# Mixer A's convolution in float32: one product per tap in place of three of bfloat16 parts

## The chip, the cores and the metric

One Trainium2 chip, all 8 cores. Every core runs the same program on its own data, and no core talks to another. The metric is the time of one execution on the device in microseconds, that of the slowest core. Cores 0 to 3 each take one latent sample (2048 tokens), cores 4 to 7 eight context sequences of 256 tokens each (2048 tokens as well).

## The reference

A backbone of two layers. Each layer normalises its input and projects it once; four token mixers work on the projection; their outputs are weighted by gates, summed and projected, and a feed-forward block follows. The change touches mixer A alone, a convolution of 31 taps along the sequence (for the latent samples along rows of 64 tokens), separately for each of 256 channels:

```python
u = a_val * jax.nn.sigmoid(a_gate)
u = along_grid(lambda t: depthwise_conv(t, p["conv_a_w"]), u, rows, vertical=False) + p["conv_a_b"]
y_a = jax.nn.silu(layernorm(u, p["ln_a_g"], p["ln_a_b"])) @ p["w_out_a"]
```

All inputs are float32.

## The kernel before

**The work of a layer.** The normalised input stands in SBUF as 8 chunks of 128 features by 2048 tokens, bfloat16; a projection is 8 products of 128x128 by 512 tokens into one PSUM bank (`pe_z`, L783). The four mixers run first, then the gates (`pe_gates`), the output projection (`pe_wo`) and the feed-forward block (`pe_ffn`). The mixers' part is a pipeline written out by hand: mixer B (a recurrence) has 16 jobs a layer, and in step s five of them are in work at different stages. `pe_step`, `act_step`, `dve_step`, `pool_step` list each engine's instructions for a step in a fixed order; an engine does them strictly in that order, and semaphores make it wait for the others.

**Where mixer A stands.** Each step has three places (i = 0, 1, 2) in which the other mixers' work is filled in (`pe_fill`, `act_fill`, `dve_fill`, `pool_fill`). Mixer A's slot is n = 3s + i - 3 (`a_slot`). Slots 0 to 7 project and stage one unit each: a chunk ch of 128 channels (chunk 1 first) and a quarter g of the tokens. Slots 5 and 9 copy the halos of chunk 1 and of chunk 0 (on GpSimd), slot 12 prepares the table of filter weights (`A_TAB`), and from slot 15 on every second slot multiplies one of 8 convolution units v (`pe_a_conv`); the weight blocks of a unit are built one slot earlier, the result leaves PSUM one slot later, and sums for the layer norm follow.

**How the convolution is done.** For a channel, its 2048 tokens are cut into 128 blocks of 16; the tokens of a block become 16 partitions, and 8 channels together fill the 128 partitions. A 31-tap filter then reaches over three neighbouring blocks (d = 0, 1, 2), and each is one product with a 128x128 weight block that is zero but for a 16x16 piece for each channel. One group is 8 channels, 128 output columns; four groups make a unit, and 8 units a layer. To keep float32's precision with bfloat16 products, both sides are split: x = hi + lo, and each tap block needs hi*hi, hi*lo and lo*hi, so 9 products a group.

**The path of the data.**
- `act_a_sig` (L1225): ScalarE's sigmoid of the gate half from its PSUM bank into `ug`; `dve_a_u` (L1476) multiplies by the value half, into `ug`. The projection's two PSUM banks come free with these (`bank_free`: "asig" and "au").
- `act_a_hi` (L1232): ScalarE writes the rounded part into `stg`, tokens in blocks (`by_phase`, `stage`); `dve_a_lo` (L1484): VectorE writes the rest. In place i of the next slot, ahead of that slot's own unit.
- `pool_a_halo` (L1971, L1973): at the borders between blocks, four strided copies with masks for each chunk, two of the high and two of the low part.
- `sp_a_in`: SyncE stores `stg` of the chunk into DRAM (`ub`, L2099), loads the float32 weight table into `tabf` (L2103, with chunk 0), and loads the chunk back into `pu` with the tokens of a block on 16 partitions (L2109, 16 transfers of 96 KB).
- slot 12: ScalarE casts `tabf` into the high half of `tab` (L1282), VectorE subtracts for the low half (L1601). On VectorE this stands ahead of the step's `k_t` (L1632), on ScalarE ahead of the step's two exponentials (L1323, L1329).
- `a_build` (L1496): VectorE spreads a group's 16-column pieces over the 8 channels: 768 elements, 6 blocks (3 high, 3 low), into one of 5 buffers `wg`.
- `pe_a_conv` (L978): waits for the loads, for the evacuation of the unit before, and for each group's build. Unit v uses chunk 1 while v < 4.
- `dve_a_evac` (L1508), `act_a_sums` (L1242), `pe_a_stat` (L989), `dve_a_sum` (L1518, L1520): bias, squares and sums over the channels.

**Around it on the path.** GpSimd's `pool_tables` (L1920 to L1934) and `pool_keys` (L1949) make the decay tables and keys of a job from ScalarE's exponential `e` (L1323); TensorE transposes the keys (L877) before its next projection. VectorE's `em` (L1646), `PT` (L1662), `qp` (L1670), `qt` (L1674) follow in each step. GpSimd also issues the weight loads (L602); one waits for the last unit of the convolution.

## Time and profile before

| | |
|---|---|
| time, median of 3 runs (us) | 2577.4 |
| lowest of the runs | 2575.76 |
| span of the profiled execution, slowest core (its own time is not listed beside it) | 2581.4 |
| spans of the 8 cores | 2566.8 to 2581.4 |
| busy, of the span: TensorE / VectorE / ScalarE / GpSimd | 84% / 46% / 30% / 31% |
| products of the convolution (L978), busy | 576, 48.0 us |
| stage of layer 0's mixers | about 60 to 420 us |

One of the three runs (2840.2) was disturbed and is not compared. A span runs from the first to the last instruction on a core. Busy time of TensorE counts products whose ends are modelled, each with a tail of some 0.2 us in which the next is already running; how far apart products stand is read from a group's time divided by its count. Idle time is put down to what ended it. TensorE's clock has two levels, 1.2 and 2.4 GHz, and the profile gives the mean share that was granted.

### The profile page before, as it was taken

The page shows a single profiled execution, that of the slowest core. Times are in us where ns is not written, and L with a number is a line of the kernel's source. Part 1 is how long each engine was busy: PE and PEld are TensorE (multiplying, and loading weights), DVE is VectorE, ACT ScalarE, POOL GpSimd, SP SyncE. Part 2 cuts the span into 40 slices and gives each one's busy share as a digit, 9 for nine tenths or more (in the row PEclk, how much of TensorE's full clock was granted, in tenths as well). Part 3 has the DMA queues.
Part 4 walks back from the last instruction along what each step waited for, and adds up shares of the span by engine and source line. Part 5 has one row for each costly group of instructions (what it writes and reads, how often), then busy time and mean ns, then how long its engine had stood idle before and what let it go on. Part 6 is the DMA issues. An engine that isn't in the chain of part 4 may idle for free.

```text
span 2581.4 us, 35713 instructions; the slowest of 8 cores (2566.8 to 2581.4 us)
## 1 busy us (share of the span) xinstructions
PE 2169.1 (84%) x12400; PEld 1015.7 (39%) x12400; DVE 1193.9 (46%) x1624; ACT 766.5 (30%) x1123; POOL 790.6 (31%) x817
## 2 busy tenths in 40 slices
PE   1575766788999899999987665688799989999997
PEld 0233432333444344444434343233344434444443
DVE  1447865676335412322364687457733452232225
ACT  1455644222222311011144554332222241101111
POOL 2444331376443300000144534116744330000011
PEclk9787878999999999999998887899999999999999
DMA  9216362213112243112251724231311312312224
GB/s 211 63 42 126 55 120 37 39 33 98 33 34 82 41 88 56 31 35 48 72 140 20 148 47 93 61 51 33 98 34 31 85 26 40 54 25 34 44 34 131
DMA packets 63839, 166.09 MB, mean 64 GB/s; under 512 B 31280, under 2 KB 40240, under 8 KB 53936
## 3 DMA queue, kind: packets, MB, share of 16 engines
q0 software_dynamic: 18544, 95.82, 22.1%
q1 hardware_dynamic: 45120, 67.98, 9.3%
q8 instruction: 103, 1.69, 0.3%
q14 instruction: 72, 0.59, 0.1%
HBM read 230.24 MB, written 29.36 MB: 101 GB/s over the span
## 4 chain that ended last, share of the span: by engine, by line
PE 67%; DVE 13%; issue 8%; DMA 4%; ACT 4%; POOL 3%; SPq 1%; DVEq 1%; ACTq 0%; POOLq 0%
PE ps L783 44%; PE ps L1166 12%; PE ps L1124 4%; PE ps L1106 3%; DMA wp<-wt 2%; DVE wk L1743 2%; DVE wg L1496 1%; PE ps L680 1%; DVE ntmp L762 1%; PE ps L862 1%; PE ps L978 1%; DMA tncm<-tb 1%; DVE PT L1662 1%; SPq L2120 1%; DVE wk L1751 1%
## 5 line engine op out<-in xcount | busy, mean ns | idle before, releaser
L783 PE MATMUL ps<-h,wp 128*128 128x512 bf16 x6272 | 1480.6, 392 | 185.9 <-DVE qt L1674 43.7
L783 PEld LDWEIGHTS ps<-h,wp 128*128 128x128 bf16 x6272 | 618.2, 100 | 973.7 <-issue 303.4
L1894 DVE TENSOR_TENSOR act<-ps,sil 128x512 bf16<-128x512 f32 x176 | 121.3, 691 | 483.1 <-PE ps L783 473.8
L602 POOL DMA_DIRECT2D wp<-wt x120 | 66.2, 552 | 851.4 <-PE ps L783 629.3
L1166 PE MATMUL ps<-act,wp 128*128 128x512 bf16 x1408 | 305.5, 379 | 4.1 <-DVE act L1894 4.1
L1428 ACT ACTIVATE sil<-ps 128x512 f32<-128x512 f32 x176 | 104.6, 597 | 643.3 <-PE ps L783 643.2
L1416 ACT ACTIVATE sg<-ps 128x512 f32<-128x512 f32 x256 | 152.9, 597 | 439.0 <-PE ps L783 311.5
L1832 DVE SCALAR_TENSOR_TENSOR x<-ps,mod,x 128x512 f32<-128x512 f32 x192 | 144.0, 750 | 242.4 <-PE ps L1166 194.9
L1166 PEld LDWEIGHTS ps<-act,wp 128*128 128x128 bf16 x1408 | 137.4, 98 | 171.2 <-issue 5.9
L1812 POOL TENSOR_TENSOR mt<-mt,pr 128x512 f32<-128x512 f32 x96 | 138.0, 1437 | 162.6 <-DVE pr L1787 161.7
L1787 DVE TENSOR_TENSOR pr<-ps,sg 128x512 f32<-128x512 f32 x128 | 88.2, 689 | 142.4 <-ACT sg L1416 74.7
L662 POOL TENSOR_TENSOR sq<-x 128x512 bf16<-128x512 f32 x80 | 92.0, 1167 | 141.1 <-DVE x L1832 91.1
L1124 PE MATMUL ps<-merged,wp 128*128 128x512 bf16 x512 | 111.8, 379 | 3.1 <-DVE pr L1789 3.1
L762 DVE TENSOR_TENSOR ntmp<-x,rstd 128x512 f32<-128x512 f32 x128 | 93.5, 766 | 40.1 <-ACT rstd L714 34.2
L1812 POOL TENSOR_TENSOR macc<-macc,pr 128x512 f32<-128x512 f32 x32 | 74.4, 2326 | 72.3 <-DVE pr L1787 71.1
L1920 POOL COPY T<-e 128x16 f32<-128x16 f32 x32 | 10.9, 341 | 260.5 <-ACT e L1323 251.8
L1812 POOL TENSOR_TENSOR merged<-mt,pr 128x512 bf16<-128x512 f32 x48 | 68.3, 1423 | 41.5 <-DVE pr L1789 39.7
L1789 DVE SCALAR_TENSOR_TENSOR pr<-ps,cpk_sb,sg 128x512 f32<-128x512 f32 x64 | 47.6, 744 | 63.9 <-POOL mt L1812 57.2
L1124 PEld LDWEIGHTS ps<-merged,wp 128*128 128x128 bf16 x512 | 50.0, 98 | 63.9 <-issue 4.0
L1949 POOL TENSOR_TENSOR keys<-em,T 128x384 bf16<-128x384 f32 (+2 forms) x96 | 73.2, 787 | 3.5 <-DVE em L1646 3.5
L818 PE MATMUL ps<-cs_bf,wp 128*128 128x1 bf16 x768 | 23.1, 164 | 51.5 <-DMA wp<-wt 41.5
L978 PE MATMUL ps<-pu,wg 128*128 128x128 bf16 x576 | 48.0, 250 | 21.2 <-DVE wg L1496 21.0
(145 smaller groups left out, 2094.3 us busy)
## 6 DMA issues: line engine op xcount, KB each, us to landing
...
```

The costliest lines, as they stand in the source:

```text
L662: eng.e.tensor_tensor(out=K.sq[kc][:], in0=xin, in1=xin, op=ALU.mult).then_inc(*S["sq_" + how].up((tag, g, kc)))
L762: dve.e.tensor_tensor(out=K.tmp[i % NTMP][:], in0=K.x[:, g, kc, :], in1=K.rstd[g % 2][:], op=ALU.mult).then_inc(*S["nt"].up((tag, g, kc)))
L783: i = K.pe.e.matmul(K.ps[bank][:], lhsT=wt[:, off + kc * step:off + kc * step + 128], rhs=K.h[:, kc, GS[g]], start=(kc == 0), stop=(kc == ...
L1106: i = pe.e.matmul(K.ps[yb][:], lhsT=w, rhs=outs[j][:, c, GS[g]], start=(c == 0), stop=(c == 1))
L1124: i = pe.e.matmul(K.ps[u % 4][:], lhsT=wt[:, o:o + 128], rhs=K.merged[:, m, GS[g]], start=(m == 0), stop=(m == KC - 1))
L1166: i = pe.e.matmul(K.ps[u % 4][:], lhsT=wt[:, o:o + 128], rhs=K.ffa[:, jj, GS[g]], start=(jj == 0), stop=(jj == 10))
L1416: act.e.activation(out=K.sg[n % 2][:], in_=K.ps[2 * (n % 3) + 1][:], func=AF.Sigmoid).then_inc(*S["sg"].up((l, m, g, j)))
L1428: act.e.activation(out=K.sil[u % 2][:], in_=K.ps[2 * (u % 2)][:], func=AF.Silu).then_inc(*S["fsil"].up((l, hf, jj, g)))
L1787: dve.e.tensor_tensor(out=dst, in0=yb[:], in1=K.sg[n % 2][:], op=ALU.mult).then_inc(*S["prod"].up(key))
L1812: gp.e.tensor_tensor(out=acc_out, in0=acc, in1=pr, op=ALU.add).then_inc(*S["gadd"].up((l, m, g, j)))
L1832: dve.e.scalar_tensor_tensor(out=K.x[:, g, n, :], in0=K.ps[u % 4][:], scalar=K.mod[:, l, c0 + n:c0 + n + 1], in1=K.x[:, g, n, :], op0=ALU. ...
L1894: dve.e.tensor_tensor(out=K.ffa[:, jj, GS[g]], in0=K.ps[2 * (u % 2) + 1][:], in1=K.sil[u % 2][:], op=ALU.mult).then_inc(*S["fact"].up((l, ...
```

## The change

High and low parts go; what is staged, copied, loaded and multiplied is float32.

- `dve_a_u` writes the product of value and gate straight from PSUM into `stg`, in blocks; `act_a_hi` and `dve_a_lo` are gone. ScalarE's sigmoid now waits for "au" of two units earlier.
- `stg`, `ub`, `pu`, `wg` and `tab` keep their bytes: half as many elements of twice the size. `pool_a_halo` does two copies for a chunk in place of four, and `sp_a_in` issues 8 loads of twice the bytes in place of 16.
- The weight table is loaded into `tab` itself; the cast and the subtraction of slot 12 are gone.
- `a_build` writes 384 float32 elements (3 blocks) in place of 768 bfloat16 ones. `chan`, its second operand, stays bfloat16.
- `pe_a_conv` does 3 float32 products a group in place of 9: 192 in two layers in place of 576.

```diff
@@ -371,7 +371,7 @@
-    K.ub_d = nc.dram_tensor("ub", [2, 128, 6144], BF16, kind="Internal").ap()
+    K.ub_d = nc.dram_tensor("ub", [2, 128, 3072], F32, kind="Internal").ap()
@@ -405,7 +405,7 @@
-    K.wg = [A.tile(f"wg{i}", [128, 768], BF16) for i in range(NWG)]
+    K.wg = [A.tile(f"wg{i}", [128, 384]) for i in range(NWG)]
@@ -422,7 +422,7 @@
-    K.pu = A.tile("pu", [128, 2, 2, 16, 192], BF16)
+    K.pu = A.tile("pu", [128, 2, 16, 192])
@@ -467,12 +467,10 @@
-    K.stg = A.tile("stg", [128, 2, 2, 16, 192], BF16)
-    A.cur = mix
-    K.tabf = A.tile("tabf", [128, 1536])
+    K.stg = A.tile("stg", [128, 2, 16, 192])
     A.cur = mix
     K.acc = A.tile("acc", [128, 32, 128])
-    K.tab = A.tile("tab", [128, 32, 2, 48], BF16)
+    K.tab = A.tile("tab", [128, 32, 48])
@@ -963,7 +961,7 @@
 def pe_a_conv(K, l, v):
     pe, S = K.pe, K.S
-    pe.wait_ge(S[f"uld{1 if v < 4 else 0}"], (l, 15))
+    pe.wait_ge(S[f"uld{1 if v < 4 else 0}"], (l, 7))
@@ -974,9 +972,8 @@
-            for t, (wh, uh) in enumerate(((0, 0), (0, 1), (1, 0))):
-                i = pe.e.matmul(out, lhsT=K.wg[w % NWG][:, (wh * 3 + d) * 128:(wh * 3 + d) * 128 + 128],
-                                rhs=apx(K.pu[:, 1 - ch, uh, gi, d:d + 1], [[6, 32], [1, 4]]), start=(d == 0 and t == 0), stop=(d == 2 and t == 2))
+            i = pe.e.matmul(out, lhsT=K.wg[w % NWG][:, d * 128:d * 128 + 128],
+                            rhs=apx(K.pu[:, 1 - ch, gi, d:d + 1], [[6, 32], [1, 4]]), start=(d == 0), stop=(d == 2))
@@ -1211,9 +1208,9 @@
-def stage(K, ch, hl, g):
-    return apx(K.stg[:, ch, hl, 0, 48 * g + 1:48 * g + 2], [[192, 16], [6, 8], [1, 4]])
+def stage(K, ch, g):
+    return apx(K.stg[:, ch, 0, 48 * g + 1:48 * g + 2], [[192, 16], [6, 8], [1, 4]])
@@ -1221,15 +1218,8 @@
-        act.wait_ge(S["aulo"], (l, j - 2))
+        act.wait_ge(S["au"], (l, j - 2))
     act.e.activation(out=K.ug[j % 2][:], in_=K.ps[K.bank[("AG", l, j)]][:], func=AF.Sigmoid).then_inc(*S["asig"].up((l, j)))
-def act_a_hi(K, l, j):
-    act, S = K.act, K.S
-    ch, g = A_UNITS[j]
-    act.wait_ge(S["au"], (l, j))
-    act.e.activation(out=stage(K, ch, 0, g), in_=by_phase(K.ug[j % 2]), func=AF.Copy).then_inc(*S["auhi"].up((l, j)))
@@ -1273,13 +1263,8 @@
 def act_fill(K, l, s, i):
     act, S = K.act, K.S
     n = a_slot(s, i)
-    if 0 < n <= 8:
-        act_a_hi(K, l, n - 1)
     if 0 <= n < 8:
         act_a_sig(K, l, n)
-    if n == A_TAB:
-        act.wait_ge(S["tabd"], l)
-        act.e.activation(out=K.tab[:, :, 0, :], in_=K.tabf[:].rearrange("p (a b) -> p a b", b=48), func=AF.Copy).then_inc(*S["tabh"].up(l))
@@ -1471,30 +1456,22 @@
 def dve_a_u(K, l, j):
     dve, S = K.dve, K.S
+    ch, g = A_UNITS[j]
     dve.wait_ge(S["zav"], (l, j))
     dve.wait_ge(S["asig"], (l, j))
-    dve.e.tensor_tensor(out=K.ug[j % 2][:], in0=K.ps[K.bank[("AV", l, j)]][:], in1=K.ug[j % 2][:], op=ALU.mult).then_inc(*S["au"].up((l, j)))
-def dve_a_lo(K, l, j):
-    dve, S = K.dve, K.S
-    ch, g = A_UNITS[j]
-    dve.wait_ge(S["au"], (l, j))
-    dve.wait_ge(S["auhi"], (l, j))
-    dve.e.tensor_tensor(out=stage(K, ch, 1, g), in0=by_phase(K.ug[j % 2]), in1=stage(K, ch, 0, g), op=ALU.subtract).then_inc(*S["aulo"].up((l, j)))
+    dve.e.tensor_tensor(out=stage(K, ch, g), in0=by_phase(K.ps[K.bank[("AV", l, j)]]), in1=by_phase(K.ug[j % 2]), op=ALU.mult).then_inc(*S["au"].up((l, j)))
 def a_build(K, eng, sig, l, w):
     S = K.S
     ch, gi = a_group(w // 4, w % 4)
-    eng.wait_ge(S["tabl"], l)
-    eng.wait_ge(S["tabh"], l)
+    eng.wait_ge(S["tabd"], l)
     eng.wait_ge(S["zav"], (l, 7))
     if w >= NWG:
         eng.wait_ge(S["cmm"], (l, w - NWG))
-    eng.e.tensor_tensor(out=K.wg[w % NWG][:].rearrange("p (a b c) -> p a b c", b=8, c=16), in0=apx(K.tab[:, 16 * ch + gi, 0, 0:1], [[16, 6], [0, 8], [1, 16]]),
-                        in1=apx(K.chan[:, 0:1], [[0, 6], [1, 8], [0, 16]]), op=ALU.mult).then_inc(*S[sig].up((l, w)))
+    eng.e.tensor_tensor(out=K.wg[w % NWG][:].rearrange("p (a b c) -> p a b c", b=8, c=16), in0=apx(K.tab[:, 16 * ch + gi, 0:1], [[16, 3], [0, 8], [1, 16]]),
+                        in1=apx(K.chan[:, 0:1], [[0, 3], [1, 8], [0, 16]]), op=ALU.mult).then_inc(*S[sig].up((l, w)))
...
@@ -1591,14 +1567,8 @@
-    if 0 < n <= 8:
-        dve_a_lo(K, l, n - 1)
     if 0 <= n < 8:
         dve_a_u(K, l, n)
-    if n == A_TAB:
-        K.dve.wait_ge(S["tabd"], l)
-        K.dve.wait_ge(S["tabh"], l)
-        K.dve.e.tensor_tensor(out=K.tab[:, :, 1, :], in0=K.tabf[:].rearrange("p (a b) -> p a b", b=48), in1=K.tab[:, :, 0, :], op=ALU.subtract).then_inc(*S["tabl"].up(l))
@@ -1963,15 +1933,13 @@
 def pool_a_halo(K, l, ch):
     gp, S = K.gp, K.S
-    gp.wait_ge(S["auhi"], (l, 3 if ch else 7))
-    gp.wait_ge(S["aulo"], (l, 3 if ch else 7))
+    gp.wait_ge(S["au"], (l, 3 if ch else 7))
     gp.wait_ge(S["apad"], l)
-    for hl in range(2):
-        u = K.stg[:, ch, hl, 0, :]
-        gp.e.tensor_tensor(out=apx(u[:, 6:7], [[192, 16], [6, 31]]), in0=apx(u[:, 4:5], [[192, 16], [6, 31]]), in1=apx(mp(K, "FL"), [[0, 16], [1, 31]]),
-                           op=ALU.mult).then_inc(*S["halo"].up((l, ch)))
-        gp.e.tensor_tensor(out=apx(u[:, 5:6], [[192, 16], [6, 31]]), in0=apx(u[:, 7:8], [[192, 16], [6, 31]]), in1=apx(mp(K, "FR"), [[0, 16], [1, 31]]),
-                           op=ALU.mult).then_inc(*S["halo"].up((l, ch)))
+    u = K.stg[:, ch, 0, :]
+    gp.e.tensor_tensor(out=apx(u[:, 6:7], [[192, 16], [6, 31]]), in0=apx(u[:, 4:5], [[192, 16], [6, 31]]), in1=apx(mp(K, "FL"), [[0, 16], [1, 31]]),
+                       op=ALU.mult).then_inc(*S["halo"].up((l, ch)))
+    gp.e.tensor_tensor(out=apx(u[:, 5:6], [[192, 16], [6, 31]]), in0=apx(u[:, 7:8], [[192, 16], [6, 31]]), in1=apx(mp(K, "FR"), [[0, 16], [1, 31]]),
+                       op=ALU.mult).then_inc(*S["halo"].up((l, ch)))
...
@@ -2096,17 +2064,16 @@
-    sp.e.dma_start(out=K.ub_d[ch], in_=K.stg[:, ch].rearrange("p a b c -> p (a b c)")).then_inc(*S[f"ust{ch}"].up(l))
+    sp.e.dma_start(out=K.ub_d[ch], in_=K.stg[:, ch].rearrange("p a b -> p (a b)")).then_inc(*S[f"ust{ch}"].up(l))
     sp.wait_ge(S[f"ust{ch}"], l)
     if ch == 0:
         sp.wait_ge(S["ust1"], l)
-        sp.e.dma_start(out=K.tabf[:], in_=K.cat_d[l]).then_inc(*S["tabd"].up(l))
+        sp.e.dma_start(out=K.tab[:].rearrange("p a b -> p (a b)"), in_=K.cat_d[l]).then_inc(*S["tabd"].up(l))
     diag_free(K, sp, l)
-    sp.wait_ge(S["aulo"], (l, 3 if ch else 7))
-    for i in range(16):
-        hl, c = divmod(i, 8)
-        src = bass.AP(K.ub_d.tensor, K.ub_d[ch, c:c + 1, hl * 3072:hl * 3072 + 1].offset, [[192, 16], [8 * 6144, 16], [1, 192]])
-        sp.e.dma_start(out=K.pu[16 * c:16 * c + 16, 1 - ch, hl], in_=src).then_inc(*S[f"uld{ch}"].up((l, i)))
+    sp.wait_ge(S["au"], (l, 3 if ch else 7))
+    for c in range(8):
+        src = bass.AP(K.ub_d.tensor, K.ub_d[ch, c:c + 1, 0:1].offset, [[192, 16], [8 * 3072, 16], [1, 192]])
+        sp.e.dma_start(out=K.pu[16 * c:16 * c + 16, 1 - ch], in_=src).then_inc(*S[f"uld{ch}"].up((l, c)))
```

Left out: the names of the signals that go, the wait for "tabl" in `dve_a_evac`, and the stage's two zero columns, now 32 elements in place of 64.

On VectorE the change moves this in the step of slot 12 of layer 0 (`tab` is the weight table, `k_t` the forget factor of a job, `ring` the states; the numbers behind the names are buffers). Before:

```order
L1440 TENSOR_TENSOR mod<-ps,cpk_sb 128x4
L1601 TENSOR_TENSOR tab<-tabf,tab 128x32x48
L1632 TENSOR_SCALAR k_t_164<-sg_t_136,omn,omlt 128x512
L1638 TENSOR_TENSOR o_acc<-o_acc,ps 128x512
L1468 SCALAR_TENSOR_TENSOR ring_123<-ring_123,dec_127,ps 128x64 x4
L1646 TENSOR_TENSOR em_163<-em_163,k_t_109 128x512
```

and now:

```order
L1425 TENSOR_TENSOR mod<-ps,cpk_sb 128x4
L1602 TENSOR_SCALAR k_t_163<-sg_t_136,omn,omlt 128x512
L1608 TENSOR_TENSOR o_acc<-o_acc,ps 128x512
L1453 SCALAR_TENSOR_TENSOR ring_123<-ring_123,dec_127,ps 128x64 x4
L1616 TENSOR_TENSOR em_162<-em_162,k_t_109 128x512
```

The 1536-element subtraction ahead of `k_t` is gone, and nothing takes its place. On GpSimd, between the keys of one job and the decay tables `T` of the next in layer 0 (slot 9, the halo of chunk 0), before:

```order
L1949 TENSOR_TENSOR keys_116<-em_163,T_124 128x4x32
L602 DMA wp_72<-wt 128x4096
L1971 TENSOR_TENSOR stg<-stg,mpk_sb 128x16x31
L1973 TENSOR_TENSOR stg<-stg,mpk_sb 128x16x31
L1971 TENSOR_TENSOR stg<-stg,mpk_sb 128x16x31
L1973 TENSOR_TENSOR stg<-stg,mpk_sb 128x16x31
L1920 COPY T_125<-e_1_111 128x16
```

and now:

```order
L1919 TENSOR_TENSOR keys_116<-em_162,T_124 128x4x32
L600 DMA wp_72<-wt 128x4096
L1939 TENSOR_TENSOR stg<-stg,mpk_sb 128x16x31
L1941 TENSOR_TENSOR stg<-stg,mpk_sb 128x16x31
L1890 COPY T_125<-e_1_111 128x16
```

Two of the four copies that stand ahead of the tables are gone. On TensorE each group's row of products stands where it did, with 3 in place of 9.

## Rows read from the trace of the kernel before

**Rows 1.** Spans of the cores (us, mean granted TensorE clock), slowest

```profile
core 6: 2581.4 us, clock 0.943
```

**Rows 2.** The page's part 4: chain that ended last, shares of the span by engine

```profile
PE 67%; DVE 13%; issue 8%; DMA 4%; ACT 4%; POOL 3%; SPq 1%; DVEq 1%; ACTq 0%; POOLq 0%
```

**Rows 3.** Windows: us, busy us of PE, PEld, DVE, ACT, POOL, TensorE clock, DMA

```profile
240.00:300.00 60.00, 42.53 (x528) 27.82 (x526) 48.75 (x76) 36.43 (x50) 18.71 (x32) 0.90 0.30 51
300.00:360.00 60.00, 38.34 (x479) 24.36 (x478) 45.98 (x79) 29.56 (x45) 27.02 (x44) 0.78 0.40 63
```

**Rows 4.** Tile wg: duration ns min/median/max, first and last start us

```profile
L978 PEld LDWEIGHTS ps<-pu,wg x576: 95/97/152, 241.6 to 1565.8; 128*128 128x128 bf16 x192
...
L1496 DVE TENSOR_TENSOR wg<-tab,cbf_sb x64: 923/950/960, 238.7 to 1563.8; 128x768 bf16<-128x768 bf16 x64
```

**Rows 5.** Chain in order of time, 204 to 206 us (start, us, what)

```profile
204.45 0.70 DVE ug L1476
...
205.24 1.10 ACT stg L1232
```

**Rows 6.** Timeline, 207 to 222 us (start, us, engine, line, what [idle before <-releaser])

```profile
207.62 2.14 POOL L1971 TENSOR_TENSOR stg<-stg,mpk_sb 128x496 bf16<-128x496 bf16 x1 [6.04 <-DVE stg L1484]
...
208.60 0.63 ACT L1323 ACTIVATE e<-sg_t 128x512 f32<-128x512 f32 x1
...
215.08 0.32 POOL L1920 COPY T<-e 128x16 f32<-128x16 f32 x1
...
216.77 1.07 POOL L1934 TENSOR_TENSOR e1t<-e,T 128x512 f32<-128x512 f32 x1
...
221.63 0.59 PE L877 MATMUL pst<-cbf_sb,keys 128*128 128x128 bf16 x4 [11.17 <-POOL keys L1949]
```

**Rows 7.** Tile stg: duration ns min/median/max, both layers

```profile
L1484 DVE TENSOR_TENSOR stg<-ug,stg x16: 1004/1032/2259, 157.7 to 1441.9; 128x512 bf16<-128x512 f32 x16
L1971 POOL TENSOR_TENSOR stg<-stg,mpk_sb x8: 1911/2186/2779, 181.0 to 1446.7; 128x496 bf16<-128x496 bf16 x8
```

**Rows 8.** Chain: eight 512-column products at the lower and at the full clock

```profile
237.82 3.59 PE ps L783 x8
...
258.96 1.74 PE ps L783 x8
```

**Rows 9.** Timeline of convolution units 0, 1, 3, 6 and 7 of layer 0

```profile
241.61 2.34 PE L978 MATMUL ps<-pu,wg 128*128 128x128 bf16 x36
...
254.83 3.91 PE L978 MATMUL ps<-pu,wg 128*128 128x128 bf16 x36 [6.04 <-DVE wg L1496]
...
276.83 3.56 DVE L1496 TENSOR_TENSOR wg<-tab,cbf_sb 128x768 bf16<-128x768 bf16 x4
...
280.54 0.70 PE L978 MATMUL ps<-pu,wg 128*128 128x128 bf16 x9 [0.17 <-DVE wg L1496]
...
317.36 3.43 PE L978 MATMUL ps<-pu,wg 128*128 128x128 bf16 x36
...
326.70 3.79 PE L978 MATMUL ps<-pu,wg 128*128 128x128 bf16 x36 [2.57 <-DVE wg L1496]
```

**Rows 10.** Timeline around the table's two parts, 227 to 234 us

```profile
227.00 1.48 ACT L1282 ACTIVATE tab<-tabf 128x1536 bf16<-128x1536 f32 x1
...
228.58 1.76 DVE L1601 TENSOR_TENSOR tab<-tabf,tab 128x1536 bf16<-128x1536 f32 x1 [2.10 <-ACT tab L1282]
...
230.33 0.61 ACT L1329 ACTIVATE em<-sg_t 128x512 f32<-128x512 f32 x1
...
232.65 1.17 DVE L1646 TENSOR_TENSOR em<-em,k_t 128x512 f32<-128x512 f32 x1
```

**Rows 11.** Tile mom: small float32 operations of VectorE

```profile
L1518 DVE TENSOR_TENSOR mom<-mom,ps x14: 389/411/422, 280.3 to 1578.2; 128x256 f32<-128x256 f32 x14
...
L1528 DVE TENSOR_TENSOR msq<-mom x2: 292/292/293, 343.6 to 1579.2; 128x128 f32<-128x128 f32 x2
```

**Rows 12.** Timeline: TensorE ahead of unit 6

```profile
316.51 0.99 PE L818 MATMUL ps<-cs_bf,wp 128*128 128x1 bf16 x32 [5.01 <-DVE mom L1518]
```

5 lines of the change are left out of this document (2 added, 3 removed).

## Prediction

> **What bounds the kernel now.** I read the spans of the cores first: the eight lie within 15 us, and core 6 is the slowest [rows 1]; its trace is the one read here. Its span is 2581.4 us, the median of the runs 2577.4, so the profiled execution is some 4 us above the median by its span alone; what lies around the span does not show, and I subtract what I find from both alike. The chain that ended last gives TensorE 67% of the span [rows 2], most of it the large products of the gates and of the feed-forward part. The convolution of mixer A does not lie there. So I read the stretches next: in layer 0 it is staged up to about 216 us and multiplied from 241 to 331 us, and there no engine is full [rows 3]. From 240 to 300 VectorE is busy 48.8 of 60 us and TensorE 42.5, and TensorE's granted clock moves between its two levels (the means of 0.90 and 0.78 are a mix of 1.2 and 2.4 GHz): the end is set by a relay of ScalarE, VectorE, GpSimd and TensorE, one hand-over after the other. Layer 1 runs the same program again, with the same operations at the same lengths (64 builds in all, the last at 1563.8 us [rows 4]). What the change is worth has to be read from this relay, leg by leg.
>
> **Leg 1: the last staged unit and the halo copies, about -5.0 us a layer.** Before, after the last VectorE product (0.70) come ScalarE's high part (1.10), VectorE's low part (1.03) and then four halo operations of GpSimd, from 207.62 to its copy at 215.08 [rows 5 to 7]. GpSimd's decay tables of the next job stand behind them in its queue, and TensorE waits 11.2 us for the keys that follow [rows 6]. Now one VectorE operation writes the stage from PSUM directly, and two halo operations remain. That operation, strided on both sides and reading PSUM, is in no row: below it is bounded by the contiguous 0.70, above by twice the median of the present strided subtraction, 2.06; I take that median, 1.03 [rows 7]. A halo operation in float32 is bounded below by the 128x512 float32 product of the decay (1.07) and above by the longest halo row (2.78); I take the present 2.15, since it handles as many elements [rows 7]. So the tables could start at 204.45 + 1.03 + 0.1 + 2 x 2.15 = 209.9 in place of 215.1: -5.2, and with float32 halos at their lower bound ScalarE's exponential, which ends at 209.2, would be next, -5.8. TensorE, released by GpSimd's keys at 221.63, would go on at 216.4. I take -5.0. The other seven staged units of a layer (their ScalarE and VectorE parts, 1.08 and 1.03 each) lie beside TensorE's projections or behind qt, and the first chunk's halo stands in GpSimd's queue ahead of tables that wait for ScalarE's exponential; I count nothing for them. A projection bank comes free 0.3 us later, since the strided product takes longer; TensorE fills the other bank in between (1.74 us for eight products [rows 8]), so this is hidden, and costs 8 x 0.3 = 2.4 us a layer if that cover were gone. SyncE issues 8 loads a chunk in place of 16, the same bytes in half as many pieces; TensorE never waited for them (it waits for builds [rows 9]), so nothing comes of it.
>
> **Leg 2: the table, about -3.0 us a layer.** ScalarE's cast (1.48) stands ahead of its exponentials, and VectorE waits 2.10 for the cast and works 1.76 on the low part ahead of k [rows 10]. Both go; the load lands in the final place. VectorE could do k when the cast started, 3 us earlier; what is late next is the exponential of the negative sum (now 230.33 to 230.94, then 1.5 earlier), which feeds the product at 232.65 [rows 10]. That could start at 229.5: -3.1. I take -3.0, with 1.5 (ScalarE alone sets it) and 3.9 (both VectorE pieces) as ends.
>
> **Leg 3: building the weight blocks, about -5.6 us a layer.** 32 builds of 768 elements a layer, 0.95 each, four in 3.56, so one every 0.88 [rows 4, 9]. Now 384 float32 elements. The rows of 128 and of 256 float32 elements (0.292 and 0.411) give 0.93 ns an element [rows 11]; 384 then take 0.53, and one stands every 0.48: -0.4 each, -1.6 for four. If the two zero strides and the mixed types cost extra, the old time per element holds, 0.48 again. On the path lie three sets of four whole: the ones before units 2, 5 and 6 of the convolution, where TensorE or VectorE's next step waits for the small sum that stands behind the builds (5.01 us ahead of unit 6 [rows 12]): 3 x 1.6 = 4.8. For units 1 and 7 TensorE waits for the first build only, 2 x 0.4. Unit 0's builds end while TensorE still projects: 0. Units 3 and 4 run at the pace of the builds and are in leg 4. If every set were on the path, it would be 12.8.
>
> **Leg 4: the products, about +6.7 us a layer.** A unit is four groups; before it is 36 products of 128 columns, 2.34 us at the full clock and 3.91 at the lower level, which the clock had reached after an idle of 6 us [rows 9]. That is 0.06 and 0.107 a product. Now it is 12 float32 products of 128 columns, and no row shows one. The lowest end is that of a bfloat16 product, 0.06. The upper end is four passes over the array, each with a weight load of 0.097 [rows 4] in line with it: 4 x (0.06 + 0.097) = 0.62 at the full clock, 4 x (0.107 + 0.097) = 0.82 at the lower. Four times as wide data is in the rows as a bfloat16 product of 512 columns: eight in 1.74 us at the full clock, 3.59 at the lower one, 0.22 and 0.43 to 0.45 each [rows 8]. I take that row as the nearest, with a little for a load that is not covered: 0.25 and 0.47. In float32 the work of a unit is then 12 x 0.25 + 0.2 for the last to come out = 3.2 (+0.9), at the lower clock 5.8 (+1.9). Unit by unit: 0, 2 and 5 at the full clock +0.9 each; 1 at the lower one +1.9; 6 and 7, which took 3.43 and 3.79 in part at the lower one, +1.4 and +1.8. Units 3 and 4 took 4.41 from the first build to the last product, with the products of 0.70 a group waiting for the builds [rows 9]; now 0.55 + 0.1 + 4 x 0.75 + 0.2 = 3.85, -0.55 each. In sum 2.7 + 1.9 + 1.4 + 1.8 - 1.1 = +6.7. A unit is on the path because TensorE's projection of the next job, or the output that VectorE waits for, stands behind it in TensorE's order. By the page FP8 and Floating Point Precision of the Trainium skill (TensorE Precision Notes), true float32 takes four passes, high and low parts against each other; the sum by that alone is the one of 0.22 a product, 3.7 us a layer less than mine.
>
> **The sum.** -5.0 - 3.0 - 5.6 + 6.7 = -6.9 us a layer, -13.8 for two. 2581.4 - 13.8 = 2567.6 for the profiled span, and 2577.4 - 14 = 2563 us for the median. What the gate and feed-forward stages do is untouched.
>
> **Rival 1: the weight loads stand in line (slower).** Place: between the products of each unit. If two loads of 0.097 a product are not covered, it takes 0.22 + 0.19 = 0.41 at the full clock and 0.43 + 0.19 = 0.62 at the lower. Units 0, 2, 5: +2.8 each, 1: +3.7, 3 and 4: 0.65 + 4 x 1.23 + 0.2 = 5.8 against 4.4, +1.4 each, 6: +3.3, 7: +3.7; 21.9 a layer against gains of 13.6, +8.3, two layers +17: 2594 us. Between 0.25 and 0.41 a layer's cost grows by 15.2, so it decides from 0.32 us a product on; slower by over 2% it gets from 0.59. For it: at 0.06 a product the loads of 0.097 already overlap each other, so covers are thin. Against it: a float32 product streams four times as long, and a load of the present length fits behind it. No row here shows it.
>
> **Rival 2: the gains are hidden.** If the relay of legs 1 and 2 is held by another hand-over (ScalarE's table loads and exponentials are never far behind), only about 6 us of the 13.6 remain against the 6.7 of the products: 2577 us. For it: ScalarE's exponential would be the next at 209.2 and 229.0. Against it: in front of TensorE's 11.2 us wait stands GpSimd alone, and its copy at 215.08 comes 6 us after that exponential [rows 6].
>
> **Rival 3: more than that.** If VectorE sets the pace throughout 240 to 340 us (48.8 of 60 busy), six or more sets of builds count (-9.6), legs 1 and 2 give 5.8 and 3.9, and the products take 0.22 (+3.0 by the same unit sums): -16.3 a layer, 2545 us. That the change does not do what it says (a float32 product that runs as one pass of 0.06) belongs here: units of 1 us instead of 2.3 to 3.9, some 15 us a layer below my leg 4, 2533 us.
>
> **How the numbers follow.** My forecast 0.52, rival 1 0.20 (with its tail beyond 0.41), rival 2 0.15, rival 3 0.13, 0.03 of it for the single pass. 2563 us is the likeliest. The range 2540 to 2600 reaches past rival 1 and takes in rival 3's first form; outside remain the single pass and a product above some 0.44. By 2% (about 52 us, near what a measurement of this kernel can tell from no change) all cases are the same: faster by more than that needs the single pass and everything on the path, 0.03; slower by more needs 0.59 us a product, 0.04; within 2% 0.93.
>
> **What would show it.** In the profile after: float32 products on `pu` and `wg` at 0.25 (0.47) apart; above 0.32 leg 4 is wrong, and the time is at or above the old one. Builds of 0.53, stage products of 1.03, halo operations of 2.15. TensorE's 11.2 us wait for the keys shorter by 5, no cast ahead of ScalarE's exponential, k some 3 us earlier after the projection. The same places again in layer 1. If the products are as said and the time is still 2577, rival 2 holds, and the waits for ScalarE will have grown. The prediction is wrong if the time leaves 2540 to 2600, or comes there with legs of other sizes.

## The result, and the profile after

The changed kernel takes 0.997 of the time of the kernel before (95% interval 0.9954 to 0.9983), which is 8 us less: 2577.4 x 0.9968 = 2569 us, where 2563 was forecast. The gain was to be 14 us and is little more than half of that. Executions in which a die runs far slower are left out of every comparison.

The spans of the profiled execution (us, mean granted TensorE clock) show that the two dies differ:

```profile
core 3: 2573.3 us, clock 0.931
core 4: 2551.2 us, clock 0.946
...
die 0 (median of its cores): 2569.5 us, clock 0.931
die 1 (median of its cores): 2557.1 us, clock 0.945
```

Die 1 is 17 us below the 2574.6 of the medians before, die 0 only 5. The windows say where (us, busy us of PE, PEld, DVE, ACT, POOL, granted clock, DMA). First core 3, then core 5, and last four microseconds of projections on core 3 and on core 4:

```profile
240.00:300.00 60.00, 48.20 (x437) 32.01 (x436) 39.44 (x72) 32.83 (x47) 17.89 (x32) 0.72 0.23 44
300.00:360.00 60.00, 43.01 (x439) 28.53 (x438) 40.31 (x78) 29.55 (x45) 25.87 (x44) 0.70 0.35 58
...
240.00:300.00 60.00, 46.82 (x522) 32.73 (x521) 43.82 (x83) 39.67 (x58) 21.70 (x39) 0.91 0.24 47
300.00:360.00 60.00, 38.47 (x446) 25.82 (x446) 42.45 (x77) 27.24 (x40) 23.72 (x38) 0.77 0.38 67
...
190.00:194.00 4.00, 4.00 (x20) 1.58 (x17) 0.16 (x1) 1.61 (x2) 0.00 (x0) 0.81 1.15 117
...
190.00:194.00 4.00, 3.84 (x61) 2.13 (x61) 3.09 (x7) 3.08 (x5) 1.84 (x6) 1.00 1.17 112
```

The chain that ended last, now that of core 3, has a little more of TensorE in it than [rows 2]:

```profile
PE 69%; DVE 12%; issue 8%; ACT 3%; POOL 3%; DMA 3%; SPq 1%; DVEq 0%; ACTq 0%; POOLq 0%
```

In the windows core 5 stands where the kernel before stood ([rows 3]: 0.90 and 0.78); core 3 is granted 0.72 and 0.70. The instructions are the same. From 190 to 194 us TensorE is busy throughout on core 3 and the grant is 0.81, neither of the two levels of 1.2 and 2.4 GHz, where core 4 has 1.00. So there are two questions: what the change does on a core whose clock is as before, and why some cores lose their clock. The legs are read on core 4, and by the distance of TensorE's transposes from a fixed point ahead of the staging (VectorE's fourth qt of the layer), against core 4 of the kernel before.

Tiles stg and wg of core 4 (duration ns min/median/max), against [rows 4, 7]:

```profile
L1462 DVE TENSOR_TENSOR stg<-ps,ug x16: 1011/1024/1049, 144.4 to 1425.0; 128x512 f32<-128x512 f32 x16
```

```profile
L975 PEld LDWEIGHTS ps<-pu,wg x384: 186/191/338, 234.7 to 1541.7; 128*128 128x128 f32 x192
...
L1473 DVE TENSOR_TENSOR wg<-tab,cbf_sb x64: 541/550/904, 229.1 to 1538.7; 128x384 f32<-128x384 f32 x64
```

The staging product takes 1.02 (1.03 forecast), a build 0.55 (0.53), a halo operation 1.5 to 2.3 (2.15; its rows stand with the last unit below). A float32 product is recorded as two instructions, each with a weight load of 0.19 that stands beside the products. Units of the convolution, core 4 (timeline: start, us, engine, line, what [idle before <-releaser]), against [rows 9, 12]:

```profile
248.32 4.88 PE L975 MATMUL ps<-pu,wg 128*128 128x128 f32 x24 [5.53 <-DVE wg L1473]
...
261.26 2.85 PE L975 MATMUL ps<-pu,wg 128*128 128x128 f32 x24
...
304.57 0.99 PE L816 MATMUL ps<-cs_bf,wp 128*128 128x1 bf16 x32 [3.14 <-DVE mom L1494]
...
305.43 5.33 PE L975 MATMUL ps<-pu,wg 128*128 128x128 f32 x24
...
316.26 4.52 PE L975 MATMUL ps<-pu,wg 128*128 128x128 f32 x24 [2.17 <-DVE wg L1473]
```

12 products in 2.85 less 0.2 for the end are 0.22 each at the full clock. At the lower level they are 0.43, by the 5.33 of unit 6; the 4.88 of unit 1 (0.39 each) is a mixture, as the grant goes from 0.50 back to 1.00 within its last microsecond or so. Ahead of unit 6 TensorE waits 3.1 for the small sum in place of 5.0, since four builds in front of it are shorter.

The last staged unit and the halos, same core, against [rows 5, 6]:

```profile
202.52 1.02 DVE L1462 TENSOR_TENSOR stg<-ps,ug 128x512 f32<-128x512 f32 x1 [3.89 <-PE ps L781]
...
203.70 2.30 POOL L1939 TENSOR_TENSOR stg<-stg,mpk_sb 128x496 f32<-128x496 f32 x1 [5.29 <-DVE stg L1462]
...
205.96 1.51 POOL L1941 TENSOR_TENSOR stg<-stg,mpk_sb 128x496 f32<-128x496 f32 x1
...
207.55 0.63 ACT L1308 ACTIVATE e<-sg_t 128x512 f32<-128x512 f32 x1
...
208.37 0.20 POOL L1890 COPY T<-e 128x16 f32<-128x16 f32 x1 [0.91 <-DVE ring L1453]
...
215.52 0.58 PE L875 MATMUL pst<-cbf_sb,keys 128*128 128x128 bf16 x4 [7.00 <-POOL keys L1919]
```

GpSimd's copy now follows the exponential by 0.2 us; before it came 6 us later. TensorE waits 7.0 for the keys in place of 11.2. From TensorE's transposes of one job's keys to those of the next it is 4.2 us less (17.5 to 13.4).

The step of the table, against [rows 10]:

```profile
223.14 0.20 POOL L1890 COPY T<-e 128x16 f32<-128x16 f32 x1 [7.77 <-ACT e L1308]
...
227.27 3.00 POOL L1919 TENSOR_TENSOR keys<-em,T 128x384 bf16<-128x384 f32 x3
...
229.10 2.52 DVE L1473 TENSOR_TENSOR wg<-tab,cbf_sb 128x384 f32<-128x384 f32 x4
...
230.41 0.58 PE L875 MATMUL pst<-cbf_sb,keys 128*128 128x128 bf16 x4 [5.64 <-POOL keys L1919]
```

Cast and subtraction are gone, and VectorE's em comes 3 us earlier. But TensorE waits for GpSimd's keys, and these take 3.00 (2.22 on the same core before). VectorE was busy beside them both times, but with other work: before mostly with PT and qp, which read PSUM, now with its scan and the builds. GpSimd's copy starts 1.3 earlier, with ScalarE's exponential, and the keys end 0.5 earlier. From transpose to transpose: 15.4 before, 14.9 now. Only 0.5 of 3 us arrives.

**A step for which the forecast had nothing.** One step ahead of the last unit (slot 6) something was lost. First the kernel before, core 4, then the changed one:

```profile
191.15 0.68 DVE L1646 TENSOR_TENSOR em<-em,k_t 128x512 f32<-128x512 f32 x1
...
191.16 0.73 POOL L1929 TENSOR_TENSOR dec<-T,mpk_sb 128x4 f32<-128x4 f32 x1
...
191.85 1.07 POOL L1934 TENSOR_TENSOR e1t<-e,T 128x512 f32<-128x512 f32 x1
...
196.01 3.26 PE L783 MATMUL ps<-h,wp 128*128 128x512 bf16 x8 [2.81 <-DVE qt L1674]
...
199.33 1.89 PE L783 MATMUL ps<-h,wp 128*128 128x512 bf16 x8
```

```profile
190.60 1.04 DVE L1462 TENSOR_TENSOR stg<-ps,ug 128x512 f32<-128x512 f32 x1 [3.38 <-PE ps L781]
...
193.01 0.20 POOL L1899 TENSOR_TENSOR dec<-T,mpk_sb 128x4 f32<-128x4 f32 x1
...
193.16 1.07 POOL L1904 TENSOR_TENSOR e1t<-e,T 128x512 f32<-128x512 f32 x1
...
193.36 1.42 DVE L1616 TENSOR_TENSOR em<-em,k_t 128x512 f32<-128x512 f32 x1
...
198.77 3.57 PE L781 MATMUL ps<-h,wp 128*128 128x512 bf16 x8 [3.73 <-DVE qt L1644]
...
202.56 2.93 PE L781 MATMUL ps<-h,wp 128*128 128x512 bf16 x8
```

The strided product stands ahead of k, the four state updates and em in VectorE's order, and ends 0.35 later than the 0.69 it replaces. Before, em and GpSimd's small operation dec started together, dec took 0.73, and em ended just as e1t began. Now dec is past when em starts and takes 0.20, e1t comes first, and em runs beside it and takes 1.42 in place of 0.68. TensorE waits 3.73 for qt in place of 2.81, and after the longer idle its clock stays at the lower level (1.2 GHz) for eight products and a part of the next eight. In the distance of the transposes this is 1.2 to 1.3 us a layer.

### The profile page after: what moved, and what is told of

Its sections match the earlier page's. It is cut to its first block, busy times and chain, and to the rows that moved or that the text cites. A ratio compares the mean times of both kernels' runs of the same rounds, so it can differ in the third digit from the quotient of the medians.

```text
span 2573.3 us, 35195 instructions; the slowest of 8 cores (2551.2 to 2573.3 us)
## 1 busy us (share of the span) xinstructions
PE 2195.9 (85%) x12208; PEld 1035.9 (40%) x12208; DVE 1150.3 (45%) x1606; ACT 747.9 (29%) x1105; POOL 770.5 (30%) x809
## 4 chain that ended last, share of the span: by engine, by line
PE 69%; DVE 12%; issue 8%; ACT 3%; POOL 3%; DMA 3%; SPq 1%; DVEq 0%; ACTq 0%; POOLq 0%
PE ps L781 45%; PE ps L1163 12%; PE ps L1121 4%; PE ps L1103 3%; PE ps L975 2%; DVE wk L1713 2%; DMA wp<-wt 2%; PE ps L678 1%; DVE ntmp L760 1%; DMA tncm<-tb 1%; SPq L2087 1%; DVE PT L1632 1%; PE ps L860 1%; POOL keys L1919 1%; DVE em L1616 1%
## 5 line engine op out<-in xcount | busy, mean ns | idle before, releaser
L975 PE MATMUL ps<-pu,wg 128*128 128x128 f32 x384 | 62.8, 335 | 14.8 <-DVE wg L1473 14.7
L975 PEld LDWEIGHTS ps<-pu,wg 128*128 128x128 f32 x384 | 61.0, 249 | 18.0 <-issue 17.3
```

Source lines behind the costliest of these rows:

```text
L975: i = pe.e.matmul(out, lhsT=K.wg[w % NWG][:, d * 128:d * 128 + 128], rhs=apx(K.pu[:, 1 - ch, gi, d:d + 1], [[6, 32], [1, 4]]), start=(d == ...
```

## The experiments

Every kernel was run in five rounds beside the kernel before. Besides the ratio I give the median of the executions in which no die was low. By "low" I mean that at least two cores have a mean granted clock of 0.936 or less over the whole execution. The medians without low ones are 2578.4 for the kernel before (57 executions) and 2565.2 for the changed kernel (7 of 24).

### Whose clock is it: the kernel before and the changed kernel again

No edit.

> The kernel before, run again as if it were a changed one, for the clocks of its cores. Open: in most timed executions of the changed kernel one to four cores show a mean granted clock of 0.925 to 0.938 and the time is 2569 to 2576 us, and only where all cores are at 0.939 or more is it 2564 to 2566. Theory (the float32 products or the denser TensorE work of this change pull one die's clock down): the kernel before shows it hardly at all, its undisturbed times stay within 2575 to 2581, and the true gain of the change by its work alone is 12 to 14 us. Rival (it comes to any program): the kernel before has cores at 0.925 to 0.935 about as often, then at 2583 to 2590, and the ratio of 0.997 is the gain of the work itself.

> The changed kernel again, unaltered, for the clocks of its cores beside those of the kernel before on the same chip. In its first 16 undisturbed executions 12 had at least two cores of one die at a mean granted clock of 0.925 to 0.938 (times 2569 to 2576), in 36 of the kernel before none had; the kernels with one part undone show it seldom (none of 17 with doubled halos, the table work or the last set of bfloat16 products, 3 of 5 with strided bfloat16 products, 1 of 5 with the moved product). Theory (it belongs to this program, whatever the mechanism): most executions have such cores, ratio 0.996 to 0.998. Rival (it came with that chip or that hour): hardly one has, times 2564 to 2566, ratio 0.9945 to 0.9955.

Measured: the kernel before against itself 0.9998 (0.9988 to 1.0009), no low die in its 8 executions nor in 49 more beside other kernels. The changed kernel again 0.9969 (0.9953 to 0.9986), low in 5 of 9; with its first set (where it was 12 of 15, not of 16) 17 of 24. Low ones have a median of 2572.2, the others 2565.2. So the low clock comes with the program, and costs some 6 us in the median. Without it the change gives 2578.4 - 2565.2 = 13.2 us. It need not be a whole die, nor layer 0: in the profile of the second set cores 6 and 7 alone have it (0.933 and 0.936), in layer 1.

### The parts of the change undone, one at a time

Builds (leg 3):

```diff
-    eng.e.tensor_tensor(out=K.wg[w % NWG][:].rearrange("p (a b c) -> p a b c", b=8, c=16), in0=apx(K.tab[...], [[16, 3], [0, 8], [1, 16]]),
-                        in1=apx(K.chan[:, 0:1], [[0, 3], [1, 8], [0, 16]]), ...
+    eng.e.tensor_tensor(out=K.wg[w % NWG][:].bitcast(BF16).rearrange("p (a b c) -> p a b c", b=8, c=16), in0=apx(K.tab[...], [[0, 6], [0, 8], [1, 16]]),
+                        in1=apx(K.chan[:, 0:1], [[0, 6], [1, 8], [0, 16]]), ...
```

> The changed kernel with leg 3 undone: a build writes 768 bfloat16 elements again into the same bytes (the weight blocks hold other numbers). Prediction: 0.95 in place of 0.55 each, sets of four whole ahead of units 2, 5 and 6 and one ahead of units 1 and 7, and units 3 and 4 at the pace of the builds: 5.6 + up to 1.4 a layer, so 11 to 14 us above the changed kernel, 1.001 to 1.002 of the kernel before. Rival 1 (every set is on the path): 12.8 a layer, 25 us above. Rival 2 (float32 products now set the pace, builds lie behind them): 0 to 4 us above.

Measured: 1.0026 (0.9999 to 1.0052), 2581.8 with no low die (8 of 9; the ninth took 2611.9): +16.6 us, 8.3 a layer. Its build (tile wg), and TensorE ahead of unit 6:

```profile
L1473 DVE TENSOR_TENSOR wg<-tab,cbf_sb x64: 945/950/1303, 231.8 to 1564.7; 128x768 bf16<-128x768 f32 x64
...
316.01 0.99 PE L816 MATMUL ps<-cs_bf,wp 128*128 128x1 bf16 x32 [5.01 <-DVE mom L1494]
```

Between "three sets" (5.6) and "every set" (12.8): 8.3 fits five whole sets (before units 2 to 6) of 1.6 and two single builds, 8.8. In core 4's trace of layer 0 the waits for the small sum are 1.4, 1.6 and 1.9 longer (ahead of units 2, 5 and 6), those for the builds of units 1 and 7 by 0.5 and 0.4, and units 3 and 4 take 0.6 each more. That is 6.9; the rest was not traced to a place.

Halos (leg 1), each pair twice:

```diff
+    for r in range(2):
+        if r: gp.wait_ge(S["halo"], (l, ch, 0, 0))
         gp.e.tensor_tensor(... "FL" ...)
+        if r: gp.wait_ge(S["halo"], (l, ch, 0, 1))
         gp.e.tensor_tensor(... "FR" ...)
```

> The changed kernel with leg 1 undone in number: each of the two halo operations of a chunk is done twice (four, as before; the same values written again). In the changed kernel GpSimd's copy into T starts at once behind ScalarE's exponential, 1 us after the last halo operation. Theory: with two more operations (3.8 us) the copy is 3 us later for chunk 0, TensorE's wait for the keys 10 in place of 7, nothing for chunk 1: 3 us a layer, 6 in all above the changed kernel, ratio 0.999. Rival (GpSimd's tables have slack, the exponential and VectorE's em set the keys): 0 to 2 us above. Other rival (halos of chunk 1 count too): 12 us above.

Measured: 0.9977 (0.9967 to 0.9987), 2571.5 with no low die (10 of 10): +6.3, as the theory has it. Its timeline, core 4: the copy comes 3 us behind the exponential, and the wait is 9.4. This undoes the two extra halo operations alone, not the high and low parts ahead of them.

```profile
210.10 0.63 ACT L1308 ACTIVATE e<-sg_t 128x512 f32<-128x512 f32 x1
...
213.55 0.67 POOL L1890 COPY T<-e 128x16 f32<-128x16 f32 x1
...
220.45 0.59 PE L875 MATMUL pst<-cbf_sb,keys 128*128 128x128 bf16 x4 [9.38 <-POOL keys L1919]
```

The table's two parts (leg 2) put back, into a place that nobody reads:

```diff
+    if n == A_TAB:
+        act.e.activation(out=K.tabx[:, :, 0, :], in_=K.tab[:], func=AF.Copy)...
+        K.dve.e.tensor_tensor(out=K.tabx[:, :, 1, :], in0=K.tab[:], in1=K.tabx[:, :, 0, :], op=ALU.subtract)...
```

> The changed kernel with leg 2 undone: ScalarE casts the table (into a place nobody reads) and VectorE subtracts, in slot 12 again. Prediction: k and em are 3 us later, 3.0 a layer, 6 in all above the changed kernel, ratio 0.999. Theory now: in the changed kernel em was ready 3 us earlier but the keys on GpSimd only 0.3 to 0.5, since GpSimd's chain starts with the exponential (1.5 earlier) and its operations then ran beside VectorE's and took 3.00 in place of 2.22 for the keys; undone, the keys are 0.3 to 1.5 us later: 1 to 3 us in all.

Measured: 0.9955 (0.9941 to 0.9969), 2565.9 (4 executions, 2562.8 to 2568.0): +0.7 us against 6 by the prediction. VectorE waits and works as before, and the wait for the keys is hardly longer (6.1 for 5.6), since they take 2.22 again. From transpose to transpose the step is some 0.5 longer in the median of the cores.

```profile
221.50 1.76 DVE L1580 TENSOR_TENSOR tabx<-tab,tabx 128x1536 bf16<-128x1536 f32 x1 [1.97 <-ACT tabx L1272]
...
227.63 2.22 POOL L1928 TENSOR_TENSOR keys<-em,T 128x384 bf16<-128x384 f32 x3
...
230.00 0.58 PE L877 MATMUL pst<-cbf_sb,keys 128*128 128x128 bf16 x4 [6.11 <-POOL keys L1928]
```

Products (leg 4), nine bfloat16 ones a group, first on the high halves of the float32 words (both operands seen as bfloat16, every second one), then on contiguous blocks of h, whose edit this is:

```diff
-            i = pe.e.matmul(out, lhsT=K.wg[w % NWG][:, d * 128:d * 128 + 128], rhs=apx(K.pu[:, 1 - ch, gi, d:d + 1], [[6, 32], [1, 4]]), ...)
+            for t in range(3):
+                i = pe.e.matmul(out, lhsT=K.h[:, (3 * d + t) % KC, ...], rhs=apx(K.h[:, (3 * d + t + 1) % KC, ...], [[6, 32], [1, 4]]), ...)
```

> The changed kernel with leg 4 undone: nine bfloat16 products a group again, each on the high half of the float32 words (the same block three times over, so the convolution's numbers are others). Builds, staging, halos, loads and table as in the changed kernel. By the prediction's unit sums with the measured 0.22 and 0.40 a product in place of 0.25 and 0.47, float32 products cost 0.5 for units 0, 2 and 5, 1.0 for 1, 1.9 for 6, 0.7 for 7: 3.7 + 1.4 for units 3 and 4, which were credited with 0.7 each from shorter builds. Theory: 4 to 5 us a layer come back, 8 to 10 in all, time some 8 us below the changed kernel, 0.9935 of the kernel before. Rival 1 (float32 products also pull a die's clock down): 12 to 16 us below and no core under 0.939. Rival 2 (the products are covered by VectorE's builds and sums): 0 to 3 us.

> Leg 4 undone once more, without the strides of two words: nine bfloat16 products a group whose operands are blocks of h (bfloat16, contiguous weights, the right side in the old pattern of 32 x 4 columns); they still wait for the builds, but read none of it, so the convolution's numbers are others. In the last run nine products with strided operands took 3.30 a unit at the full clock, longer than the three float32 ones (2.85). Theory: here a unit takes 2.34 at the full clock and 3.9 at the lower, 0.5 to 1.4 less than float32; of this 1 to 3 us a layer reach the end, 2 to 6 in all on the undisturbed cores, and with the die clocks 8 us (0.9935). Rival (the products are covered, and shorter ones let TensorE's clock fall in the next projection): within 1 us of the changed kernel on undisturbed cores, ratio 0.995.

Measured: strided 0.9946 (0.9933 to 0.9959, low in 2 of 5), contiguous 0.9911 (0.9892 to 0.993). One unit at the full clock in each, strided first:

```profile
261.40 3.30 PE L978 MATMUL ps<-pu,wg 128*128 128x128 bf16 x36
```

```profile
262.84 2.33 PE L978 MATMUL ps<-h 128*128 128x128 bf16 x36
```

The first is no undoing: its units are longer than the float32 ones at the full clock, and on core 4 layer 0 moved by 0.3 us only from the seventh to the fourteenth set of transposes. The second is one: 2553.7 with no low die (3 executions), -11.5 us, 5.7 a layer. Its core 4 gives 5.8 and 4.4 over the same stretch (layers 0 and 1). The eight units together are 6.5 shorter there in layer 0, so nearly all of the products' time is on the path. The rival (covered products) falls.

### The step that was not foreseen

VectorE's product of slot 6 behind k and the updates, in the changed kernel (twice) and in the kernel before:

```diff
-    if 0 <= n < 8:
+    if 0 <= n < 8 and n != 6:
         dve_a_u(K, l, n)
...
         dve_states(K, l, b)
+    if s == 3:
+        dve_a_u(K, l, 6)
```

> The changed kernel with one VectorE instruction moved in each layer: the stage product of slot 6 (1.04 us at 190.60 on core 4) comes after k and the four state updates, not ahead of k. Theory: in the changed kernel this product ends 2 us later than the 0.69 product it replaces; em then falls on GpSimd's e1t and takes 1.42 in place of 0.68, TensorE waits 3.73 in place of 2.8 for qt, and its clock goes to the lower level, so that 16 products of 512 columns take 3.57 + 2.93 in place of 3.26 + 1.89 or 1.89 + 1.89. With the move em is at 0.7 again, the wait for qt 2 us or below, and those products take 1.9 + 1.9: 2 to 4 us a layer, the time 4 to 8 us below the changed kernel (0.994 to 0.995 of the kernel before in place of 0.997). Rival (the loss in that step comes from elsewhere, the clock falls by chance): em at 0.7, but the products at 3.3 to 3.6 as now, and the time within 2 us of the changed kernel's.

> The changed kernel with VectorE's stage product of slot 6 behind k and the state updates, a second time, since the first set had only five undisturbed executions. Theory: again 0.992 to 0.993 of the kernel before, 8 us below those executions of the changed kernel in which no die falls. Rival (the first set was lucky with the dies' clocks): 0.994 or more.

> The kernel before with the move of the second run: VectorE's product of slot 6 behind k and the four state updates. It tells whether the 12 us of that run belong to the change or to any version of the program. In the kernel before em (0.68) ends as GpSimd's e1t begins, and TensorE waits 2.8 for qt. Theory (the move repairs what the change had broken): k and the updates come some 1 to 2 us earlier and the next projection at the full clock, 1 to 2 us a layer, 2 to 4 in all, ratio 0.9985. Rival (the place was bad all along): 5 us a layer, 10 to 12 in all, ratio 0.996.

Measured: 0.9923 (0.9905 to 0.9942) and 0.9939 (0.9915 to 0.9963), low in 1 of 5 and 3 of 6; with no low die 2556.5 (7 executions), 8.7 below the changed kernel. In the kernel before the same move gives 0.9983 (0.9973 to 0.9992), 5.1 us. So both are true in part: the place costs the old kernel 5 us too, and the change made it 3.6 us dearer. Core 4 of the moved version: em ends 1 us ahead of e1t, the wait is 1.15, and the next products have the full clock.

```profile
191.20 0.69 DVE L1618 TENSOR_TENSOR em<-em,k_t 128x512 f32<-128x512 f32 x1 [0.37 <-ACT em L1314]
...
192.86 1.07 POOL L1906 TENSOR_TENSOR e1t<-e,T 128x512 f32<-128x512 f32 x1
...
195.38 1.89 PE L781 MATMUL ps<-h,wp 128*128 128x512 bf16 x8 [1.15 <-DVE qt L1646]
```

A contiguous product, copied into the stage by ScalarE a slot later:

```diff
-    dve.e.tensor_tensor(out=stage(K, ch, g), in0=by_phase(K.ps[...]), in1=by_phase(K.ug[j % 2]), ...)
+    dve.e.tensor_tensor(out=K.ug[j % 2][:], in0=K.ps[...][:], in1=K.ug[j % 2][:], ...)
+    act.e.activation(out=stage(K, ch, g), in_=by_phase(K.ug[j % 2]), func=AF.Copy)...
```

> The changed kernel with half of leg 1 undone: VectorE multiplies into ug again (contiguous, 0.69), and ScalarE copies it into the stage (float32, one slot later, some 1.1). Halos wait for that copy. Theory (the strided 1.03 of slot 6, which ends 0.35 later, pushes em onto GpSimd's e1t and so costs 1.3 us a layer in that step): em takes 0.7 again, TensorE waits 2.8 for qt and its products keep the full clock or get it back within the first eight, 1.3 us a layer gained there; the last unit's halos come 0.8 later, of which at most 0.8 is lost: 0 to 1 us a layer below the changed kernel, 0 to 2 in all. Rival (that step is lost for another reason, such as the eight DMA transfers or the order of the product): em still 1.4, wait still 3.7, and the time 1 to 3 us above the changed kernel.

> Both repairs of the staging step: VectorE multiplies into ug (0.69), ScalarE copies into the stage a slot later, and slot 6's product stands behind k and the state updates. Theory: the move alone already brings the wait for qt to 1.2 and the products to the full clock, so little is left: the last unit's halos come later (0.8), ratio 0.992 to 0.993 in executions with all clocks at 0.939 or more, 2556 to 2559. Rival (the contiguous product helps in all eight units): 2550 to 2553.

Measured: the copy alone 0.9939 (0.9923 to 0.9955), 2562.0, 3.2 below the changed kernel; with the move 0.9904 (0.9889 to 0.9918), 2553.8, the fastest of those that leave nothing out, 25 us below the kernel before. No low die in 9 executions. Core 4 of the first: em and e1t stand as before the change, and so does the wait.

```profile
193.04 0.69 DVE L1625 TENSOR_TENSOR em<-em,k_t 128x512 f32<-128x512 f32 x1
...
193.74 1.07 POOL L1913 TENSOR_TENSOR e1t<-e,T 128x512 f32<-128x512 f32 x1
...
197.90 3.29 PE L781 MATMUL ps<-h,wp 128*128 128x512 bf16 x8 [2.83 <-DVE qt L1653]
```

The transposes of that step stand 0.1 and 0.0 us from where they stood before the change (layers 0 and 1), in place of 1.3 and 1.2. GpSimd's dec is at 0.74 again as well. So the strided product on VectorE, 0.35 us longer, is the cause of that step's loss, and the ScalarE copy of 1.08 in its place costs less.

The small sum ahead of the builds, on top of the move (`dve_a_sum` and the loop over `a_build` in `dve_fill` change places):

> The same move, and in the convolution VectorE does the small sum of a unit ahead of the four builds that stood in front of it, not behind them. It tells whether the shorter builds are worth what they are because that sum waits behind them. In the changed kernel TensorE waits 3.1 us for the sum at 304.6 and 0.3 to 0.6 at three more units. Theory (the sum behind the builds is what makes builds count): 3 to 5 us a layer less, ratio 0.989. Rival (TensorE then waits the same time for the builds, which come 0.3 later for each sum): within 2 us of the version with the move alone.

Measured: 0.9925 (0.9911 to 0.994), 2557.9: no gain over the move. The rival holds: on core 4 the wait for the sum ahead of unit 6 is 1.5 for 3.1, that for the builds of unit 7 is 2.5 for 2.2.

### What pulls the die's clock

Nine bfloat16 products with the move, and every float32 product twice (`for d in (0, 1, 2, 0, 1, 2)`, one sum):

> The changed kernel with the moved product (denser than any other here) and nine bfloat16 products a group on blocks of h in place of three float32 ones (the convolution's numbers are others). Theory (the float32 products pull the die's clock): no core under 0.937 in any undisturbed execution, though TensorE waits least here; time 2543 to 2548, ratio 0.9875. Rival (the density of the work around them does it): two cores at 0.925 to 0.935 in about half of the executions, as with the moved product alone, and a ratio of 0.990.

> The changed kernel with every float32 product done twice (six a group, into the same sum; the convolution comes out doubled ahead of its bias). Price by the prediction's unit sums with the measured 0.22 and 0.40 a product: 12 x 0.22 = 2.6 more for six units, 4.8 more for units 1 and 6: 25 a layer, 50 in all, 2615 us, if every unit is on the path; 20 in all if VectorE's builds and sums cover more than half. Theory (the float32 products pull the die's clock): nearly every undisturbed execution has two or more cores under 0.935, and the windows of the convolution on them stand at a granted clock near 0.7. Rival (density): it falls less often than in the changed kernel, since TensorE is the one waited for and VectorE idles more.

Measured: 0.9899 (0.9881 to 0.9917), low in 2 of 3 executions, with one core at 0.934 in the other; doubled 1.0084 (1.0066 to 1.0103), 2602.1. By the mean clock none of its 4 executions is low. Here is a span of the first, then a window of the doubled kernel on core 5 and on core 2:

```profile
core 0: 2549.8 us, clock 0.935
...
240.00:300.00 60.00, 49.11 (x442) 36.59 (x440) 32.79 (x60) 26.07 (x37) 16.95 (x31) 0.76 0.14 28
...
240.00:300.00 60.00, 46.63 (x463) 36.13 (x470) 36.67 (x67) 28.98 (x41) 16.94 (x31) 0.90 0.14 28
```

The first answer shows that float32 products are not needed: without any, cores are low. The second does not speak against them. In the doubled kernel's profile cores 0, 1, 4 and 5 have the same loss in layer 0 (on core 5 the grant is 0.81 from 190 to 196 us, TensorE being busy throughout), and need 10 us more than the others for eight jobs (167 for 157). The mean over the execution hides it, since the undisturbed cores of this kernel stand at 0.946 to 0.949; so 0.936 is too low a line here, and for its other executions it can't be told. Density alone is not it either, as far as five executions tell: the fastest version is never low (0 of 5). What sets it stays open.

As a price, the doubling is 2602.1 - 2565.2 = 37 us, but with that loss in it. Between cores without it (2, 3, 6 and 7 of its profile, median span 2586.1, and die 1 of the changed kernel, 2557.1) it is 29, or 15 a layer of the 25 that all units on the path would give.

## Why the prediction was right or wrong

Three steps failed: "I count nothing" for the other staged units, the -3.0 of leg 2, and "I subtract what I find from both alike", which takes the clock to be untouched. Legs 3 and 4 had the right mechanism and a wrong size. The prediction called itself wrong also if the time came with legs of other sizes, and so it did.

**Leg 1, right, a little too large.** -4.2 a layer in its step for -5.0; the halo operations by themselves are 3.2 (6.3 for two). As the prediction said for fast halos, the exponential is next in line.

**The other seven staged units ("I count nothing"): wrong.** The prediction asked who waits for the bank, found TensorE covered, and priced the gone cover at 0.3 us a unit. It did not ask what stands behind the product in VectorE's own order. There 0.35 us put em behind the start of e1t and cost 1.3 a layer, shown by the copy version (1.6 a layer back).

**Leg 2, wrong: -0.35 by its undoing, -0.5 in the trace, for -3.0.** The sum was taken at em on VectorE. TensorE waits for the keys on GpSimd, whose tables start from the other exponential, only 1.3 earlier, and which took 0.8 longer beside VectorE's scan and builds. That end, "1.5 (ScalarE alone sets it)", was itself too high.

**Leg 3, mechanism right, too small: -8.3 for -5.6.** The prediction had another 1.1, of units 3 and 4, in leg 4; with it the comparison is 8.3 with 6.7. The sum behind the builds of units 2, 5 and 6 is shown by the waits; that the sets before units 3 and 4 count in full is argued from the size alone.

**Leg 4, mechanism right, too dear: +5.7 for +6.7 (5.8 and 4.4 in the traces).** A product takes 0.22 and 0.43, where 0.25 and 0.47 were taken: the nearest row [rows 8] had 0.22 and 0.43 to 0.45, and the additions to it were not needed. By the page FP8 and Floating Point Precision of the Trainium skill (TensorE Precision Notes) true float32 takes four passes; the trace agrees in the time, 0.22 is the price of four times as many columns. The 6.7 holds the 1.1 that shorter builds give to units 3 and 4, which the undoing does not; without it the prediction charged 7.8 for the other six units alone, and the 5.7 of all eight is to be compared with that. Rival 1 falls: loads of 0.19 stand beside the products, and none in line is seen at 0.22.

**The sum.** -13.2 us where no die is low, for -13.8: by luck the mis-sized terms nearly cancel (a layer's leg 1 too large by 0.8 and leg 2 by 2.6, a loss of 1.3 left out, against leg 3 too small by 2.7 and leg 4 too dear by 1.0). That agreement is no proof of the terms. The measured ones sum to -5.9 a layer, -11.8 for two, so 1.4 us of the 13.2 have no term; the undoings need not add up, as each was made with the rest of the change in place. The measured ratio gives 8 us, 5 short of the 13.2, for the step "subtract what I find": the executions were taken to keep their clock, and in 17 of 24 two or more cores do not. Why they do not is open. For leg 2 alone rival 2 was right: the gain was hidden by another hand-over.
